# Dealing the pieces of five projection panels unevenly over the tiles of a state-space scan

### What does this kernel compute?

```python
proj = h @ w_in                      # h = rms_norm(x, g_mix)
u_ssm, q, k, v, qi, ki, wi, qm, gates = jnp.split(proj, offs, axis=-1)
km, vm = jnp.split(rms_norm(mem, g_mem) @ w_mem_kv, 2, axis=-1)
...
def s5_branch(u, ...):
    bu = jnp.einsum('bsgh,gph->bsgp', uf.astype(jnp.complex64), b_bar)
    a = jnp.broadcast_to(lam_bar, (1, seq) + lam_bar.shape)
    _, states = lax.associative_scan(_ssm_combine, (a, bu), axis=1)
    y = jnp.real(jnp.einsum('bsgp,ghp->bsgh', states, c))
    ...
```

### What does the change do?

The list of 20 pieces is the same and in the same order; what changes is how many stand in TensorE's queue at each tile. Before, tiles 0 to 11 had one each and tiles 12 to 15 two each. Now tiles 1, 5 and 9 have three, the others up to 13 one, and tiles 14 and 15 none. Nothing is changed on any other engine.

| tile | 0 | 1 | 2 | 3 | 4 | 5 | 6 | 7 | 8 | 9 | 10 | 11 | 12 | 13 | 14 | 15 |
|---|---|---|---|---|---|---|---|---|---|---|---|---|---|---|---|---|
| pieces before | 1 | 1 | 1 | 1 | 1 | 1 | 1 | 1 | 1 | 1 | 1 | 1 | 2 | 2 | 2 | 2 |
| pieces now | 1 | 3 | 1 | 1 | 1 | 3 | 1 | 1 | 1 | 3 | 1 | 1 | 1 | 1 | 0 | 0 |

```diff
 SCAN_PANELS = ("km", "vm", "kvi", "q", "qm")
 SCAN_PIECES = [(n, kh, t) for n in SCAN_PANELS for kh in range(2) for t in range(2)]
+PIECES_AT = [3 if T in (1, 5, 9) else 1 for T in range(14)] + [0, 0]
...
             for T in range(SSM_TILES):
                 if T + 3 < SSM_TILES:
                     drive(T + 3)
-                for piece in SCAN_PIECES[T + max(0, T - 12):T + 1 + max(0, T - 11)]:
+                for piece in SCAN_PIECES[sum(PIECES_AT[:T]):sum(PIECES_AT[:T + 1])]:
                     scan_piece(*piece)
                 if T >= 2:
                     read_out(T - 2)
```

### What does the profiler show before the change?

How to read it: one execution, slowest core, us unless ns; L and a number is a source line. 1 busy time by engine, 2 the same in 40 slices (tenths; PEclk the granted TensorE clock), 3 DMA queues, 4 the chain that set the end, 5 groups by cost and what they waited for, 6 DMA issues and landing times.

```text
span 2518.6 us, 29086 instructions
## 1 busy us (share of the span) xinstructions
PE 2313.8 (92%) x9901; PEld 1650.1 (66%) x9901; DVE 1485.1 (59%) x1501; ACT 1156.6 (46%) x1174; POOL 424.3 (17%) x151
## 2 busy tenths in 40 slices
PE   6899995999999999989987889999899978889997
PEld 4344544566566565558877766788688777667886
DVE  6966337888888888855545434455455464424554
ACT  4122414666666766643324546433343244464332
POOL 2640000000000000010005456300100053555000
PEclk8899997999999999999988999999999998999999
DMA  5234252999999999945543243555355432434652
GB/s 211 67 117 131 87 178 103 354 368 366 363 363 360 369 361 360 383 156 182 183 133 102 88 132 132 168 184 183 118 196 187 136 126 74 134 117 142 201 184 91
DMA packets 166450, 496.80 MB, mean 197 GB/s; under 512 B 10272, under 2 KB 21792, under 8 KB 136400
## 3 DMA queue, kind: packets, MB, share of 16 engines
q1 hardware_dynamic: 164528, 491.70, 55.2%
q10 hardware_dynamic: 1616, 3.24, 0.4%
q0 software_dynamic: 208, 0.59, 0.1%
HBM read 494.45 MB, written 1.05 MB: 197 GB/s over the span
## 4 chain that ended last, share of the span: by engine, by line
PE 66%; issue 14%; DVE 10%; POOL 6%; ACT 3%; DVEq 0%; DMA 0%; ACTq 0%; POOLq 0%
PE ps L967 11%; PE ps L968 11%; PE ps L969 11%; PE ps L1347 9%; PE ps L1018 6%; POOL w_lo L3041 6%; PE ps L1328 5%; PE ps L1332 5%; PE ps L1038 1%; PE ps L1316 1%; PE ps L1109 1%; PE ps L1385 1%; DVE W_r L2704 1%; ACT w_hi L1790 1%; PE ps L1364 1%
## 5 line engine op out<-in xcount | busy, mean ns | idle before, releaser
L3041 POOL TENSOR_TENSOR w_lo<-raw,w_hi 128x2048 fp32r<-128x2048 f32 x72 | 335.1, 4672 | 1599.8 <-ACT w_hi L1592 1404.5
L1592 ACT ACTIVATE w_hi<-raw 128x2048 fp32r<-128x2048 f32 (+1 forms) x204 | 378.9, 1865 | 459.2 <-PE ps L969 414.2
L967 PE MATMUL ps<-w_hi,a_hi 128*128 128x512 f32 (+1 forms) x1216 | 476.4, 392 | 54.7 <-POOL w_lo L3041 29.9
L968 PE MATMUL ps<-w_lo,a_hi 128*128 128x512 f32 (+1 forms) x1216 | 466.9, 384 | 0.0
L969 PE MATMUL ps<-w_hi,a_lo 128*128 128x512 f32 (+1 forms) x1216 | 465.3, 383 | 0.0
L2065 DVE TENSOR_TENSOR w_lo<-raw,w_hi 128x2048 fp32r<-128x2048 f32 (+1 forms) x132 | 293.1, 2227 | 264.4 <-ACT w_hi L1592 257.2
L967 PEld LDWEIGHTS ps<-w_hi,a_hi 128*128 128x128 f32 x1216 | 236.1, 194 | 105.9 <-POOL w_lo L3041 32.6
L969 PEld LDWEIGHTS ps<-w_hi,a_lo 128*128 128x128 f32 x1216 | 235.3, 194 | 44.4
L968 PEld LDWEIGHTS ps<-w_lo,a_hi 128*128 128x128 f32 x1216 | 236.2, 194 | 40.8
L1328 PE MATMUL ps<-w_hi,W_r 128*128 128x512 f32 x468 | 190.8, 408 | 5.4 <-DVE w_lo L2704 4.7
L967 PE MATMUL ps<-w_hi,y_hi 128*128 128x512 f32 x384 | 156.8, 408 | 18.4 <-DVEq L2530 18.4
(11 more groups left out here) (404 smaller groups left out, 3747.6 us busy)
## 6 DMA issues: line engine op xcount, KB each, us to landing
raw<-in_w_in SPq DMA_DIRECT2D x56, 1024.0 KB, 5.1
raw<-in_ffn_w_gate SPq DMA_DIRECT2D x44, 1024.0 KB, 5.1
raw<-in_ffn_w_up SPq DMA_DIRECT2D x44, 1024.0 KB, 5.1
raw<-in_ffn_w_down SPq DMA_DIRECT2D x40, 1024.0 KB, 5.0
raw<-in_w_up SPq DMA_DIRECT2D x30, 1024.0 KB, 7.9
raw<-in_w_gate SPq DMA_DIRECT2D x30, 1024.0 KB, 7.1
lo_f<-in_w_up SPq DMA_DIRECT2D x30, 1024.0 KB, 8.1
lo_f<-in_w_down SPq DMA_DIRECT2D x29, 1024.0 KB, 7.6
```

The lines of the kernel that those rows point to most:

```text
L967: pe.matmul(dst, a_h, b_h, start=first, stop=False, **kw)
L968: pe.matmul(dst, a_h, b_l, start=False, stop=False, **kw)
L1592: act.activation(E.view(w_hi, name), E.view(raw, name), ACT.Copy).then_inc(hi_split, 1)
L3041: pool.tensor_tensor(E.view(w_lo, name), E.view(raw, name), E.view(w_hi, name).bitcast(F32), ALU.subtract)\
```

### How long did it take before?

| what | value |
|---|---|
| median of 3 runs | 2520.83 us (2520.52 to 2522.07) |
| profiled execution, its own time | 2520.5 us |
| span of its trace | 2518.6 us |
| TensorE (PE) busy | 2313.8 us, 92% |
| VectorE (DVE) busy | 1485.1 us, 59% |
| ScalarE (ACT) busy | 1156.6 us, 46% |
| GpSimd (POOL) busy | 424.3 us, 17% |
| chain that ended last | PE 66%, issue 14%, DVE 10%, POOL 6%, ACT 3% |

### What was expected?

TensorE's in-order queue was taken as the bound: resuming near 123.5, pieces ending near 165, some 11 us of pent-up rotations, gate panels near 176 or 177 instead of 167.74. About 10.5 us later gave 2531.3 us, range 2525.5 to 2535.5.

### Did it help?

New time over old: 1.0059, so slower.

The changed kernel takes 2535.39 us (median of 6 runs, 2533.27 to 2538.29), beside 2521.4 us of the kernel before in runs of the same kind: a ratio of 1.0059, with a 95% interval of 1.0047 to 1.0072. It is slower by 14 us by the medians. The profiled execution has a span of 2535.5 us, 16.9 more than before, and TensorE's work is what it was.

The account below looks back on a forecast made before the run.

Parts of the forecast that it names:

- The mechanism: TensorE's queue: q's first piece at tile 8 blocks until ScalarE copies kvi behind tables 3; TensorE resumes near 123.5, not 117.90.
- The rival: Scan, in the follow-ups' forecasts: uneven dealing itself costs; copies-first kernel stays at 2524 us or more; no chance given.
- The stall at tile 5: TensorE's queue: kvi blocked behind tables 2 delays read-outs, so rotations, so VectorE, by an estimated 3 us.
- The end of the last piece: TensorE in the scan: eight pieces left at 3.57 us, slow start, driving terms and read-outs end near 165 us.
- The pent-up end of the scan: Scan's end: rotations of half tile 13, all of 14 and 15, gaps and last read-out, near 11 us in all.
- VectorE's delay: VectorE in the scan: held back an estimated 3 us by read-outs and rotations delayed through the tile 5 stall.
- TensorE's low clock: Start of the gate panels, near 176 or 177 us: they may lose 2 us more by starting at the low clock.
- The sum: Whole kernel: the gate panels' delay reaches the end, about 10.5 us, giving 2531.3 us.
- The other side: Scan: early fills keep TensorE ahead, VectorE's chain sets the end, about 8 us shorter, 2513 us; chance of faster 0.06.

### Why was the prediction right in direction and too small?

**The mechanism held.** Forecast was that, with the pieces dealt so, q's first piece would stand in TensorE's queue ahead of the angle tables behind which ScalarE copies out kvi, and would block the queue (VectorE makes angles for the third time at tile 9, ScalarE turns them into tables 3, and only then copies kvi out of the two banks that q needs). In the trace TensorE stands for 13.97 us in front of that piece, at tile 8, until ScalarE has made tables 3 (120.43 to 123.76) and copied kvi's first half (to 124.48). The work behind it was ready: GpSimd had finished the rotation that tile 6's read-out needs at 105.87, and the read-out ran at 129.75. The Trainium skill, page "PSUM — Partial Sum Buffer", section "Engine vs sequencer instructions", says that matmuls start and complete in program order; the trace agrees, with those 23.88 us between the read-out's data and its start, the stall of 13.97 us among them.

**The main cause, shown.** With ScalarE copying each panel before it makes the next tables, and the dealing of the change kept, the kernel took 2513.17 us instead of 2535.39, and less than the kernel before (ratio to it 0.9973, 0.9963 to 0.9984). With the same done for kvi alone, which removes the 13.97 us wait and leaves the one at tile 5, it took 2519.12 us, level with the kernel before. So the wait behind tables 3 costs about 16.3 us and accounts for the outcome by itself. A part of the change gains: with three pieces at tile 1 alone, and no later panel begun ahead of the angles that its banks wait for, the kernel took 2515.17 us (ratio 0.9979, 0.9969 to 0.9988). The rival was that three pieces in front of a read-out, or tiles without a piece at the end, cost the time; both are still there in the kernel of 2513.17 us. In the changed kernel tile 9's three pieces do hold back a read-out, and through GpSimd cost VectorE 6.40 us, but only because the stall makes them start at 131.79; with the copies first they start at 104.14 and VectorE waits for no rotation.

**The stall at tile 5.** There kvi's first piece is blocked in the same way behind tables 2, for 7.36 us. Forecast was that this delays VectorE by about 3 us. Measured were a wait of VectorE of 4.29 us and a restart of TensorE, after the stall at tile 8, at 124.48 instead of the forecast 123.5. That term was 1 us short.

**The end of the last piece** was forecast near 165 us and came at 164.07.

**The pent-up end of the scan is the term that was mis-sized.** Forecast were 11 us from the end of the pieces to the gate panels: GpSimd's rotations (half of tile 13's and all of 14's and 15's, 9.4 us), gaps and the last read-out. It took 178.70 - 164.07 = 14.63 us. The step that failed is VectorE's delay: the sum held VectorE back by 3 us, at tile 5, and by nothing for the read-outs held up at tiles 8 and 9, and so counted GpSimd's steps as if VectorE had long ended. But VectorE waited 17.04 us in all for rotations held back by late read-outs, and ended its last scan at 172.43 instead of 154.21. GpSimd waited 0.69 us for it and could begin the last tile's rotation only then (172.58 to 176.78; the read-out from 176.83 on). What was left of tile 13's rotation took 3.10 us instead of 1.44, tile 14's 4.62 instead of 3.98. The two steps that write tile 13's states took 0.99 and 0.98 us while VectorE was still at work, and those of tile 15, after VectorE had ended, 0.72 us each. With the pieces ending a little early, the gate panels start 10.96 us later than before, where the forecast had about 9.

**TensorE's low clock.** Some 2 us were forecast as a possible loss at the first gate panel. It took 15.83 us instead of 14.00, 1.83 more, after a stretch (169 to 179 us) in which TensorE was busy for 4.08 of 10 us and the granted clock was 0.50, its lower level of 1.2 GHz. The Trainium skill, page "TensorE: Matmul & The Clock Gate", Part 1, section "What's actually happening", says that the gate goes by how busy the engine has been recently; this stretch agrees. A second loss was put at nothing: at the third gate panel 2.04 + 2.74 = 4.78 us in one trace of the changed kernel (5.18 against 3.14 us for the product before the panel, 16.74 against 14.00 for the panel), and 3.08 in a second trace of it (5.00 and 15.22 us).

**The sum.** 10.96 + 1.83 + 4.78 = 17.57 us by the third panel, of which 16.9 are left in the span of that execution. In the second trace the gate panels start at 179.70 and the three terms are 11.96 + 2.00 + 3.08 = 17.04 us, of which 14.8 are left. Forecast were 10.5 us and 2531.3 us; the medians are 14.0 us apart, and the ratio of 1.0059 (1.0047 to 1.0072) is 11.9 to 18.2 us of 2521.4. The direction and the cause were right, the size was too small by some 2 us at the start of the gate panels and by the second slow stretch where it occurs. In what share of executions that is, no run shows.

**The other side** was put at 2513 us, for the case that no read-out that matters is delayed and VectorE's chain sets the end. In the changed kernel the blocked tiles did delay read-outs. With the copies put first, in another kernel, that case came about: VectorE waited for no rotation and the kernel took 2513.17 us.

### What carries over to other kernels?

An engine works through its queue in order, so filling a wait with other work is safe only if nothing that the filler itself waits for stands behind the event that the queue is waiting for; here the filler needed a bank whose copy stood, on ScalarE, behind tables made from the very angles during whose making TensorE had been waiting. Follow each filler's wait through the other engines' program orders before moving it; putting the copies of full banks ahead of a wait on ScalarE turned the same dealing from 2535.39 to 2513.17 us. And where three engines hand tiles round in a ring, a stall on one of them comes back as a lag of the others (here VectorE ended 18.2 us later than before): count it again at the end of the ring, not only where it happens.

### What did the runs show of the hardware?

The granted clock fell after the same work in some traces and not in others. Before the third gate panel TensorE makes 16 transposes and then waits 1.76 to 1.78 us; in the traces of the kernel before and of the kernel with all copies first the product that follows took 3.14 us, and in the other four traces 5.00 to 5.18 us. Two stretches, the transposes with the wait and then the product, in the changed kernel (stretch, TensorE and its weight loads, VectorE, ScalarE, GpSimd busy, granted clock, DMA share, GB/s):

```profile
215.80:219.50 3.70, 1.98 (x17) 1.73 (x16) 1.59 (x5) 3.08 (x5) 0.00 (x0) 1.00 0.70 211
219.50:224.60 5.10, 5.04 (x16) 3.45 (x16) 1.99 (x5) 1.79 (x3) 0.00 (x0) 0.55 0.14 53
```

and in the kernel before:

```profile
203.00:206.70 3.70, 1.98 (x17) 1.73 (x16) 1.92 (x6) 3.08 (x5) 0.00 (x0) 1.00 0.69 213
206.70:210.00 3.30, 3.25 (x17) 2.47 (x18) 0.94 (x3) 1.52 (x3) 0.00 (x0) 1.00 0.20 79
```

TensorE is busy for 1.98 of 3.70 us in both, at the full clock; after it the clock is 0.55 in one and 1.00 in the other. What decides it was not tried. The two traces without the fall are of other kernels than the four with it, and both traces of the changed kernel have it, so whether it goes by the kernel or by the execution is not shown; a hint at the execution is that the traced runs of the kernel with kvi alone copied first (2522.55 us) and of the one with three pieces at tile 1 alone (2520.38 us) are the slowest of the runs compared of their kernels. The fall is worth some 3 to 5 us here.

VectorE's times also go with GpSimd's work: in the changed kernel the subtraction of 128x256 elements on L2247 took 0.42 to 0.43 us with GpSimd idle (starts at 87.40, 122.34, 126.16 and 138.30 us) and 1.37 to 1.40 us beside its rotation (106.20, 156.77, 168.87).
